# A hybrid encoder on one core: the low parts of the projection weights on one engine, and the convolution in runs of eight

### What does this kernel compute?

```python
DEPTH, SEQ, D_MODEL, DN_CONV = 2, 256, 1024, 5

def short_conv(u, w):                 # a centred convolution of 5 taps, per channel
    pad = (DN_CONV - 1) // 2
    return lax.conv_general_dilated(u, w[:, None, :], window_strides=(1,), padding=[(pad, pad)],
                                    dimension_numbers=('NWC', 'WIO', 'NWC'), feature_group_count=u.shape[-1])

def delta_branch(q, k, v, z, a, b, conv_w, ...):
    qkv = jax.nn.silu(short_conv(jnp.concatenate([q, k, v], -1), conv_w))
    ...

def hybrid_mixer(x, w_in, ...):
    proj = x @ w_in                   # 256 x 1024 @ 1024 x 6432
    aq, ak, av, dq, dk, dvv, dz, dab, pu, gates = jnp.split(proj, points, axis=-1)
    o_attn = windowed_gqa(aq, ak, av, ...)
    o_delta = delta_branch(dq, dk, dvv, dz, dab[:, :, :2], dab[:, :, 2:], ...)
    o_pool = pool_branch(pu, pool_w, pool_scale)
    ...
    return merged @ w_out

for layer in range(DEPTH):
    y = hybrid_mixer(h, w_in[layer], ...)
    h = layer_norm(DEEPNORM_ALPHA * h + y, ln1_g[layer], ln1_b[layer])
    y = swiglu(h, ...) if layer % 2 == 0 else moe_swiglu(h, ...)
    h = layer_norm(DEEPNORM_ALPHA * h + y, ln2_g[layer], ln2_b[layer])
```

### What does the change do?

GpSimd makes no low part of the projection any more; all 25 of each layer are made on VectorE, in order, the first four ahead of the copies of hT. The 60 operations of the convolution (six pairs of tiles, five taps, two tiles each) no longer run ten at a time behind one low part, but eight at a time behind two. ScalarE applies silu after every third tile from tile 5 instead of every second from tile 4. TensorE waits on one count instead of two.

```diff
--- before.py
+++ after.py
@@ -379,9 +379,7 @@
             return v.rearrange("p (k n) -> p k n", n=512 if P1_PARTS[n][0] in ("z", "pu") else P)
 
 
-        P1_LOW_V = [[0] + [n for n in range(len(P1_PARTS)) if n % 2 or n >= 20]]
-        P1_LOW_V.append(P1_LOW_V[0][2:])
-        P1_LOW_P = [[n for n in range(len(P1_PARTS)) if n not in v] for v in P1_LOW_V]
+        P1_LOWS = len(P1_PARTS)
 
         MIX_PARTS = [(f"branch{n}", j) for n in GATE_ORDER for j in range(4)] + [(f"out{hf}", j) for hf in range(2) for j in range(4)]
         MIX_HI = (0, 1, 2, 0, 1, 2, 0, 1, 2, 5, 3, 0, 4, 1, 2, 3, 0, 4, 1, 2)
@@ -395,11 +393,11 @@
         def mix_hi(n):
             return mix_bufs[MIX_HI[n]]
 
-        def mix_low_at(l, n):
-
-            return len(P1_LOW_V[l]) + 2 + n + 1 + (2 if n >= 4 else 0)
-
-        OD_LOW = [len(v) + 2 + 4 + 2 for v in P1_LOW_V]
+        def mix_low_at(n):
+
+            return P1_LOWS + 2 + n + 1 + (2 if n >= 4 else 0)
+
+        OD_LOW = P1_LOWS + 2 + 4 + 2
 
         def w_lo(s):
             return lo_ring[:, s * SLOT:(s + 1) * SLOT] if s < MIX_SLOTS else lo_extra[:, (s - MIX_SLOTS) * SLOT:(s - MIX_SLOTS + 1) * SLOT]
@@ -559,7 +557,7 @@
         arrived = sem("arrived")
         p1_mm, p1_ev = lsem("p1_mm"), lsem("p1_ev")
         pads = lsem("pads")
-        p1_high, p1_low_v, p1_low_p, p1_used = (lsem(n) for n in ("p1_high", "p1_low_v", "p1_low_p", "p1_used"))
+        p1_high, p1_low_v, p1_used = (lsem(n) for n in ("p1_high", "p1_low_v", "p1_used"))
         conv_st = lsem("conv_st")
         silu_done = lsem("silu_done")
         sq_done, ss_mm, rs_done, nrm_done = lsem("sq_done"), lsem("ss_mm"), lsem("rs_done"), lsem("nrm_done")
@@ -800,21 +798,13 @@
                 g.memset(convin[:, :, 258:260], 0.0).then_inc(pads, 1)
                 if l < 1:
                     params(0)
-                def low(n):
-                    pool.wait_ge(p1_high, n + 1)
-                    g.tensor_tensor(p1_part(w_lo, n), p1_part(slot, n), p1_hi(n).bitcast(F32), ALU.subtract).then_inc(p1_low_p, 1)
-
                 if l < 1:
 
 
                     pool.dma_start(router, A["router_w"][0].rearrange("(k p) e -> p k e", p=P)).then_inc(router_in, 16)
                     pool.wait_ge(rows_ev, 1)
                     pool.dma_start(A["rows"], bias_rows.rearrange("h (a n) -> h a n", a=1).to_broadcast([QH, COPIES, 512])).then_inc(rows_out, 16)
-                for n in P1_LOW_P[l][:2 * l]:
-                    low(n)
                 pool.dma_start(poolw, A["pool_w"][l:l + 1].rearrange("a g c d -> c (a g) d")).then_inc(poolw_in, 16)
-                for n in P1_LOW_P[l][2 * l:9 + 2 * l]:
-                    low(n)
                 if l < 1:
 
                     pool.wait_ge(rows_out, 16)
@@ -1014,10 +1004,7 @@
                 def p1_halves(n):
 
                     loaded(ring, *P1_PARTS[n])
-                    if n in P1_LOW_V[l]:
-                        pe.wait_ge(p1_low_v, P1_LOW_V[l].index(n) + 1)
-                    else:
-                        pe.wait_ge(p1_low_p, P1_LOW_P[l].index(n) + 1)
+                    pe.wait_ge(p1_low_v, n + 1)
                     return p1_hi(n), p1_part(w_lo, n)
 
                 def p1_tile(name, j):
@@ -1422,7 +1409,7 @@
                 def mix_weights(n):
 
                     loaded(ring, MIX_PARTS[n][0])
-                    pe.wait_ge(p1_low_v, mix_low_at(l, n))
+                    pe.wait_ge(p1_low_v, mix_low_at(n))
                     return mix_hi(n), mix_part(w_lo, n)
 
                 def three(o, xh, xl, hi, lo, first, end):
@@ -1438,7 +1425,7 @@
                         if a == 1 and k == 0 and j == 0:
                             pe.wait_ge(gate_raw, 12)
                             pe.wait_ge(ot_ev, 2)
-                            pe.wait_ge(p1_low_v, OD_LOW[l])
+                            pe.wait_ge(p1_low_v, OD_LOW)
                         c, tok = slice(hf * 512, hf * 512 + 512), slice(T * P, T * P + P)
                         last = three(ps[4 * a + j][:, :], xh[:, k, tok], xl[:, k, tok], hi[:, c], lo[:, c], k == 0, k == BT - 1)
                         if k == BT - 1:
@@ -1447,7 +1434,7 @@
                         last.then_inc(p1_mm, 1)
 
                 pe.wait_ge(o_done, 4)
-                pe.wait_ge(p1_low_v, len(P1_LOW_V[l]) + 1)
+                pe.wait_ge(p1_low_v, P1_LOWS + 1)
                 for k in range(2):
                     branch_part(0, k, oPh, oPl)
                 pe.wait_ge(od_done, 1)
@@ -1722,8 +1709,8 @@
                         high(u + 4)
                     elif 17 <= u:
                         high(u)
-                    if u >= 4 and u % 2 == 0 and (u - 4) // 2 < 6:
-                        silu((u - 4) // 2)
+                    if u >= 5 and u % 3 == 2:
+                        silu((u - 5) // 3)
 
                 act.wait_ge(consts_in, 16)
                 act.wait_ge(params_in, l * (16 * N_PARAMS) + 16 * N_PARAMS)
@@ -2064,7 +2051,7 @@
                     dve.wait_ge(next_layer, 1)
                     dve.sem_inc(arrived, 1)
                 turned_lo(xTl, xTh, 0)
-                for n in (0, 1, 3)[2 * l:]:
+                for n in range(4):
                     low(n)
                 for i in range(4):
                     v.tensor_copy(hT[:, 4 * (i % 2):4 * (i % 2) + 4, (i // 2) * P:(i // 2) * P + P],
@@ -2072,22 +2059,24 @@
                 dve.wait_ge(params_in, l * (16 * N_PARAMS) + 16 * N_PARAMS)
                 dve.wait_ge(pads, 2)
 
-                for j in range(6):
-                    low(2 * j + 5)
-                    dve.wait_ge(p1_ev, 2 * j + 2)
-                    for tap in range(CONV):
-                        for q in range(2):
-                            t = 2 * j + q
-                            o = (kT, qT, vT)[t // 4][:, t % 4, :]
-                            w = convw[:, CONV * t + tap:CONV * t + tap + 1]
-                            src = convin[:, t, tap:tap + SEQ]
-                            if tap == 0:
-                                ts(o, src, w, None, ALU.mult).then_inc(conv_st, 1)
-                            else:
-                                dve.wait_ge(conv_st, 10 * j + 2 * tap + q - 1)
-                                stt(o, src, w, o, ALU.mult, ALU.add).then_inc(conv_st, 1)
-                low(17)
-                low(19)
+                def conv(i):
+                    j, tap, q = i // 10, i % 10 // 2, i % 2
+                    t = 2 * j + q
+                    o = (kT, qT, vT)[t // 4][:, t % 4, :]
+                    w = convw[:, CONV * t + tap:CONV * t + tap + 1]
+                    src = convin[:, t, tap:tap + SEQ]
+                    if tap == 0:
+                        dve.wait_ge(p1_ev, 2 * j + 2)
+                        ts(o, src, w, None, ALU.mult).then_inc(conv_st, 1)
+                    else:
+                        dve.wait_ge(conv_st, 10 * j + 2 * tap + q - 1)
+                        stt(o, src, w, o, ALU.mult, ALU.add).then_inc(conv_st, 1)
+
+                for n in range(4, 20):
+                    low(n)
+                    if n % 2:
+                        for i in range(8 * (n // 2 - 2), min(60, 8 * (n // 2 - 1))):
+                            conv(i)
                 dve.wait_ge(consts_in, 16)
 
                 def of_norm(c):
```

### What does the profiler show before the change?

One profiled execution on the slowest core, in us unless ns is written; L12 is line 12 of the kernel. 1 busy time (PEld: TensorE's weight loads), 2 busy tenths in 40 slices (PEclk: granted clock), 3 DMA queues, 4 the chain that ended last, 5 costly groups with the idle time before them and its releaser, 6 DMA issues.

```text
span 1917.3 us, 35742 instructions
## 1 busy us (share of the span) xinstructions
PE 1807.3 (94%) x14160; PEld 1461.2 (76%) x14160; DVE 1398.8 (73%) x1598; ACT 1163.3 (61%) x1428; POOL 243.8 (13%) x207
## 2 busy tenths in 40 slices
PE   7999899899969999899899999999999999999993
PEld 6866557799969766567688888888888888888882
DVE  5744436655568534346799999999999899998996
ACT  4562216344434742242678888888888888888873
POOL 3304322300024113303100000000000000000001
PEclk9999999999989999999899999999999999999997
DMA  7531126865243312058699999999999999999972
GB/s 268 170 144 47 47 90 266 312 270 217 90 162 147 140 45 74 20 198 333 250 380 361 396 372 376 382 364 391 376 377 380 367 393 375 378 378 363 392 298 77
DMA packets 43912, 501.67 MB, mean 262 GB/s; under 512 B 5224, under 2 KB 5768, under 8 KB 15264
## 3 DMA queue, kind: packets, MB, share of 16 engines
q1 hardware_dynamic: 34512, 467.94, 63.1%
q0 software_dynamic: 9296, 32.20, 4.8%
HBM read 479.67 MB, written 20.45 MB: 261 GB/s over the span
## 4 chain that ended last, share of the span: by engine, by line
PE 87%; DVE 6%; issue 2%; ACT 2%; DMA 2%; POOL 0%; SPq 0%; ACTq 0%; DVEq 0%; POOLq 0%
PE ps L976 85%; DVE M L2028 2%; PE ps L1606 1%; DMA ring<-in_w_in 1%; DVE h L2028 1%; DVE lo_ring L2025 1%; DVE M L2031 1%; ACT M L1650 1%; ACT w_hi L1650 0%; PE ps L1638 0%; DVE lnst L2350 0%; PE ps L1173 0%; PE ps L1478 0%; DMA strip<-yrows,row_of 0%; DVE M L2025 0%
## 5 line engine op out<-in xcount | busy, mean ns | idle before, releaser
L2025 DVE TENSOR_TENSOR lo_ring<-ring,w_hi 128x1024 fp32r<-128x1024 f32 x388 | 462.2, 1223 | 42.0 <-ACT w_hi L1650 22.5
L1650 ACT ACTIVATE w_hi<-ring 128x1024 fp32r<-128x1024 f32 x388 | 402.4, 1058 | 71.9 <-PE ps L976 65.1
L2025 DVE TENSOR_TENSOR lo_extra<-M,w_hi 128x1024 fp32r<-128x1024 f32 x288 | 344.9, 1223 | 23.2 <-ACT w_hi L1650 6.1
L976 PE MATMUL ps<-w_hi,xgh 128*128 128x512 f32 x896 | 355.2, 396 | 4.3 <-DVE lo_ring L2025 2.2
L976 PE MATMUL ps<-w_hi,xgl 128*128 128x512 f32 x896 | 349.7, 390 | 0.0
L1650 ACT ACTIVATE w_hi<-M 128x1024 fp32r<-128x1024 f32 x288 | 300.7, 1059 | 50.3 <-PE ps L976 50.3
L1650 ACT ACTIVATE M<-ps 128x512 f32<-128x512 f32 (+3 forms) x254 | 135.6, 544 | 268.9 <-PE ps L976 253.0
L976 PE MATMUL ps<-lo_ring,xgh 128*128 128x512 f32 x576 | 224.3, 389 | 0.0
L976 PEld LDWEIGHTS ps<-w_hi,xgh 128*128 128x128 f32 x896 | 168.2, 188 | 42.4 <-DVE lo_ring L2025 7.2
L976 PE MATMUL ps<-ring,hT 128*128 128x512 f32 (+2 forms) x512 | 198.8, 531 | 0.3 <-issue 0.3
L976 PEld LDWEIGHTS ps<-w_hi,xgl 128*128 128x128 f32 x896 | 168.2, 188 | 36.0
(11 more groups left out here) (228 smaller groups left out, 3138.3 us busy)
## 6 DMA issues: line engine op xcount, KB each, us to landing
ring<-in_moe_wg SPq DMA_DIRECT2D x41, 2048.0 KB, 9.0
ring<-in_moe_wu SPq DMA_DIRECT2D x32, 2048.0 KB, 9.4
M<-in_moe_wd SPq DMA_DIRECT2D x32, 2048.0 KB, 9.2
M<-in_moe_wu SPq DMA_DIRECT2D x24, 2048.0 KB, 9.8
ring<-in_moe_wd SPq DMA_DIRECT2D x24, 2048.0 KB, 9.7
ring<-in_w_in SPq DMA_DIRECT2D x22, 2048.0 KB, 7.6
M<-in_moe_wg SPq DMA_DIRECT2D x16, 2048.0 KB, 9.4
ring<-in_ffn_w SPq DMA_DIRECT2D x9, 2048.0 KB, 9.3
```

Source lines behind the costliest of these rows:

```text
L976: return t.matmul(o, a, b, start=start, stop=stop, skip_group_check=shared)
L1650: return nc.scalar.activation(o, i, func, **kw)
L2025: return v.tensor_tensor(o, a, b, op)
```

### What were the times without the change?

| What | Before |
|---|---|
| median of 3 runs | 1921.31 us |
| profiled execution, its own time | 1918.87 us |
| its span | 1917.3 us |
| TensorE matmuls busy | 1807.3 us, 94% |
| VectorE busy | 1398.8 us, 73% |
| ScalarE busy | 1163.3 us, 61% |
| GpSimd busy | 243.8 us, 13% |
| chain that ended last, by engine | PE 87%, DVE 6%, issue 2%, ACT 2%, DMA 2% |
| low part on VectorE (line 2025), 388 of them | 1.223 us each |
| low part on GpSimd (line 805), 20 of them | 2.576 us median, 2.345 to 5.046 |
| granted TensorE clock, mean | 0.975 |

### What was expected?

TensorE, busy for 94% of the span, was taken to set the pace; about 5.5 us from layer 0 and about 4 us from layer 1 gave 1921.3 - 9.8 = 1911.5 us, with 1905.5 to 1917.5 us to hold 8 times in 10.

### What happened to the run time?

The edit hardly moved the run time (-0.3%).

| What | Before | After |
|---|---|---|
| median of 19 runs each | 1918.51 us (1914.20 to 1924.26) | 1912.58 us (1907.71 to 1919.34) |
| ratio to before | 1 | 0.997, 95% interval 0.996 to 0.9981 |
| profiled execution, its own time | 1918.87 us | 1909.75 us |
| its span | 1917.3 us | 1908.2 us |
| closing normalisation of layer 0, four operations | 9.25 us | 5.24 us |

The kernel is 5.9 us, 0.3%, faster by the medians. The two profiled executions lie 9.1 us apart, but single runs of one kernel spread over some 10 us, so the size is taken from the medians, and the profiles only tell where time went.

The account below looks back on a forecast made before the run.

Parts of the forecast that it names:

- That moving a low part shortens VectorE's own work: Convolution in the projection: each low part on GpSimd costs VectorE about 2.1 us, on VectorE itself 1.2 us.
- the eight short taps from 43.73 us (3.24 us): Convolution on VectorE: eight taps take 3.24 us with GpSimd idle, against 5.38 us while it works on a low part.
- That VectorE and TensorE nearly keep step, with VectorE a little ahead: Projection, per two tiles: VectorE needs 5.6 us, TensorE 5.3 up to 5.7 us; VectorE starts with a small lead.
- Layer 1, forecast at about 4 us: Layer 1: 4.4 us from layer 0's closing normalisation, 0.9 us from fewer pauses, against low part 0 coming 1.2 us later.
- 0.9 for fewer pauses: Layer 1's convolution: fewer pauses give 0.9 us.
- Layer 0, forecast at about 5.5 us: Layer 0's projection: some 4.5 us of TensorE pauses and slow clock go, and the third low part comes 1.2 us sooner.
- The pauses: Layer 0: TensorE idles of 1.8, 0.4 and 0.3 us and the slow clock after go, some 4.5 us.
- the third low part: Layer 0: it comes 1.2 us sooner, as VectorE needs 1.2 us where GpSimd takes 2.4 us.
- the forecast sum of 9.8 us: Whole kernel: both layers' gains sum to 9.5 to 10 us, nearly all reaching the end: 1921.3 - 9.8 = 1911.5 us.
- The way to a slower end, that the long taps are not GpSimd's doing: Convolution: taps stay long, VectorE needs 7 to 8 us for two tiles, kernel near 1932 us; slower by over 0.3%: 0.05.

### Why the prediction held, and the step of it that missed

**The main cause.** The kernel became 5.9 us faster (1918.51 to 1912.58 us, ratio 0.997, 0.996 to 0.9981) because GpSimd's 128x1024 subtractions no longer stop VectorE. A tap of the convolution beside one took 2.6 us instead of 0.47 us, and the four operations of layer 0's closing normalisation took 9.25 us beside two of them and 5.24 us without. Putting nine such subtractions back on GpSimd in layer 0, with results that nobody uses, made the kernel with all low parts on VectorE and a late bias table (its transfers held back, see layer 0 below) 12.6 us slower (1907.73 to 1920.29 us), and returned the 2.6 us taps.

The Trainium skill, page "SBUF — State Buffer", section "Who interferes with whom", says that a VectorE instruction with two SBUF inputs and a GpSimd instruction that reads SBUF exclude each other, and that the second one waits in full. The trace agrees: a tap has two SBUF inputs and stands still 2.1 us, the rest of GpSimd's subtraction, rather than running at a lower rate.

**That moving a low part shortens VectorE's own work: right.** The forecast priced it at 1.2 us on VectorE against 2.1 us of standstill. VectorE made 20 more low parts and was busy for 9 us less (1398.8 to 1390.0 us). With 20 times 1.22 us for the added ones, some 33 us of standstill went, an estimate from these figures, or 1.7 us for each low part and not 2.1 us: some of them met no VectorE operation, as the one from 80.60 to 82.99 us. One reading behind this step was wrong: the eight short taps from 43.73 us (3.24 us) were taken as beside an idle GpSimd, but a subtraction of GpSimd began at 45.33 us beside them. There it was GpSimd that was held up: it took 5.05 us.

**That VectorE and TensorE nearly keep step, with VectorE a little ahead: right.** For two tiles VectorE took 5.2 us with the strip late (35.18 to 40.35 us; forecast 5.6 us) and TensorE 5.66 to 5.76 us. From 40 us on TensorE has no pause in the convolution of either layer. The grouping in runs of eight adds nothing to it that a trace shows: with all low parts on VectorE and runs of ten, the thirteenth tile was evacuated at 58.33 us against 58.20 us with runs of eight, both with the late bias table. By the medians runs of ten were 3.0 us slower (1910.71 to 1907.73 us, intervals that overlap); no trace shows where, and that stays open.

**Layer 1, forecast at about 4 us (4.4 for the closing normalisation of layer 0, less 1.2 for low part 0 on VectorE, plus 0.9 for fewer pauses): right in mechanism, a little too large.** The normalisation gave 4.0 us, as its four operations take 5.24 us alone and not four times 1.2 us, and low part 0 cost 1.2 us. Moving only low parts 0, 1 and 2 of layer 1 to VectorE in the kernel before (0 and 1 were both GpSimd's in layer 1), which frees the normalisation, took 2.9 us off the time (1915.82 us, ratio 0.9976, 0.996 to 0.9993). The 0.9 us did not come: the pauses went, but from the first product of layer 1 to attention's first score operation both traces take 76.5 us (572.85 to 649.37 us before, 567.11 to 643.62 us after), as a tile took TensorE 2.88 us there and not 2.83 us. From layer 0's last residual additions to the copy of the cumulative decays in layer 1 the traces differ by 3.5 us (140.2 us from 554.52 to 694.70 us before, 136.7 us from 551.56 to 688.29 us after).

**Layer 0, forecast at about 5.5 us: this step missed.** In the profile attention's first score operation comes only 1.6 us sooner (102.31 to 100.76 us), and the end of the layer 3.0 us sooner (554.52 to 551.56 us), of which 1.4 us arise where nothing was changed. The pauses went as forecast, and the third low part came even sooner than the forecast 1.2 us (TensorE goes on with it at 25.17 us instead of 27.22 us, 0.9 us of that because its weights landed sooner), but the sum left out what GpSimd does once its low parts are gone. Its queue goes on at once to the four transfers of attention's bias table, the strip, at 21.4 us instead of 82.9 us, long before anyone reads it near 100 us. They fill the DMA engines together with the weights: dq lands at 32.3 us instead of 29.6 us. While ScalarE waits for it, it copies out no tile, so TensorE pauses 2.3 us before the fifth tile, and 0.9 us after the pause its clock falls to the lower level (0.72 in 34 to 40 us). Later ScalarE waits 2.2 us for dv and 1.9 us for the block of k, v and the decay inputs. With the same transfers held back to 74 us the kernel took 1907.73 us (ratio 0.9944, 0.9924 to 0.9963), 11.0 us faster than before (1918.73 us beside it) and 4.9 us faster than the change as made, and its thirteenth tile was evacuated 4.3 us sooner than in the change as made. Its first score operation comes at 94.87 us, 7.4 us sooner than before; about 1.7 us of that are a stretch at low clock (0.57 in 72 to 76 us) that the trace before has and this one has not, so an estimated 5.7 us are left for the low parts, against the 5.5 us forecast. So the forecast sum of 9.8 us is about what moving the low parts is worth by itself, and the early transfers took about 4.9 us of it back. The change in layer 0 alone with the strip late took off 6.7 us (ratio 0.9968, 0.9955 to 0.9982, so 3.5 to 8.6 us), and the 5.5 us lie in that interval.

The Trainium skill, page "DMA: Bandwidth & Descriptors", section "Queues, rings and completion order", says that each DMA engine takes turns between the queues that have work for it, packet by packet. The traces agree in this: dq landed at 32.34 us, while the strip issued from 21.44 us took some 20 us to land, so the weights went on arriving beside it, only slower. The turns themselves no run here shows. What the sharing cost is in the windows: the engines moved 256 GB/s in 34 to 40 us, against 373 GB/s there with the strip held back.

**The time, 1911.5 us, in a range of 1905.5 to 1917.5 us.** The measured 1912.58 us lies in it, in part because the kernel before came out at 1918.5 us over 19 runs and not at the 1921.3 us of the first three. The gain was 5.9 us and not 9.8 us. That the time came out within 1.1 us of the forecast is luck: a start 2.8 us lower than assumed offset most of the missing 3.9 us.

**The way to a slower end, that the long taps are not GpSimd's doing: wrong.** All taps were below 0.49 us once GpSimd's subtractions were gone.

**What stays open.** The early strip in the kernel before delayed the loads in the same way (dq at 32.75 us), but its 1920.60 us (ratio 1.0011, 0.9994 to 1.0028) can't be told from no cost, so 4.9 us is its price in the changed kernel alone. Of the 9.1 us between the two profiled executions, 6.4 us are reached by 690 us; the other 2.7 us arise where nothing was changed. The medians are only 5.9 us apart, so these are taken for the spread of single executions, which no run tests.

### What carries over to other kernels?

Work on GpSimd beside VectorE is not free just because GpSimd is idle: look at the longest VectorE operation of a group, not at its mean, and if it exceeds the median by about the length of a GpSimd operation, moving that work onto VectorE can make VectorE faster. When work is taken off an engine, read what stands next in that engine's queue: here four transfers moved 61 us forward onto a full DMA system and took back nearly half of the gain, and one wait on a count that the kernel had anyway put them back. Then size a gain in a part that TensorE waits for together with the clock that follows the pause.

### What did the runs show of the hardware that was not expected?

The exclusion works both ways and hits other forms than taps: two scalings of 128x256 with one tensor input took 2.75 us beside GpSimd and 0.60 us without, and GpSimd's own subtraction took from 2.35 up to 5.05 us. In the kernel before, VectorE and then GpSimd:

```profile
34.09 2.75 DVE L2031 TENSOR_SCALAR M<-M,convw 128x256 f32<-128x256 f32 x2
...
43.20 0.60 DVE L2031 TENSOR_SCALAR M<-M,convw 128x256 f32<-128x256 f32 x2
...
24.73 2.35 POOL L805 TENSOR_TENSOR lo_ring<-ring,p_hi 128x1024 fp32r<-128x1024 f32 x1 [16.74 <-ACT p_hi L1650]
...
45.33 5.05 POOL L805 TENSOR_TENSOR lo_ring<-ring,p_hi 128x1024 fp32r<-128x1024 f32 x1 [3.86 <-ACT p_hi L1650]
```

TensorE's clock also fell to its lower level where the engine was busy throughout. In the trace of the kernel before it was 0.57 in 72 to 76 us and in that of the kernel with the strip late it was 0.50 in 608 to 612 us, each with 4.00 of 4.00 us busy; the other traces have such a stretch there, elsewhere or not at all. Each costs 1.7 us or more (4 us times 0.43 in the first) and adds to the spread of single runs. The two windows, before and then strip late:

```profile
72.00:76.00 4.00, 4.00 (x23) 4.00 (x22) 2.81 (x8) 1.11 (x5) 0.00 (x0) 0.57 0.78 256
```

```profile
608.00:612.00 4.00, 4.00 (x20) 4.00 (x20) 0.00 (x0) 0.38 (x2) 0.00 (x0) 0.50 0.73 229
```

A tile of 24 products took 2.83 us in some stretches and 2.88 us in others: 2.83 before and with the strip late, 2.88 after, and with runs of ten 2.88 in layer 0 and 2.83 at the start of layer 1 of one execution. What sets it stays open. Over the 17 tiles of a projection it is 0.9 us, as large as some of the terms above.
